# Sample sequences of the last mLSTM head spread into the branch stage, and a new order inside that stage

**Trace summary.** One profiled execution on the slowest core, in us unless ns is written; L12 is line 12 of the kernel. 1 busy time (PEld: TensorE's weight loads), 2 busy tenths in 40 slices (PEclk: granted clock), 3 DMA queues, 4 the chain that ended last, 5 costly groups with the idle time before them and its releaser, 6 DMA issues.

```text
span 2774.7 us, 36179 instructions; the slowest of 8 cores (2714.3 to 2774.7 us)
## 1 busy us (share of the span) xinstructions
PE 2371.3 (85%) x13106; PEld 1212.3 (44%) x13266; DVE 752.4 (27%) x1452; ACT 614.5 (22%) x896; POOL 53.8 (2%) x104
## 2 busy tenths in 40 slices
PE   0787987847999799988999799795599999999898
PEld 0553544423444344433444344332366566666443
DVE  0421122210124422244222522335122121212133
ACT  0422224410123321332213321233101111110111
POOL 0000010000000000000000000000000000000000
PEclk9998999978999999999999999896799999999987
DMA  9476876451366365664556545654555747555832
GB/s 194 141 180 140 160 136 101 75 106 54 73 169 179 127 188 126 176 180 136 173 141 175 167 145 128 199 213 132 116 126 113 165 92 154 123 118 122 171 129 114
DMA packets 72952, 392.27 MB, mean 141 GB/s; under 512 B 8888, under 2 KB 15160, under 8 KB 43070
## 3 DMA queue, kind: packets, MB, share of 16 engines
q0 software_dynamic: 15296, 136.08, 29.3%
q1 hardware_dynamic: 57486, 253.87, 26.7%
HBM read 428.80 MB, written 97.65 MB: 190 GB/s over the span
## 4 chain that ended last, share of the span: by engine, by line
PE 71%; DMA 14%; DVE 5%; issue 4%; ACT 2%; SPq 2%; another core or an unknown queue 2%; DVEq 0%; ACTq 0%; POOL 0%; POOLq 0%
PE ps L434 65%; DMA s_C0f<-sC 3%; DMA s_hpl<-hps 2%; DVE s_C0f L1373 2%; PE ps L772 2%; DMA s_yt<-yin 2%; DMA Cs<-s_C0f 1%; DMA mv<-s_kvf 1%; PE ps L441 1%; PE ps L778 1%; DVE s_gbc L1358 1%; DMA s_W<-w_out 1%; DMA np_<-s_nst 1%; DMA yin<-s_yfc 1%
## 5 line engine op out<-in xcount | busy, mean ns | idle before, releaser
L434 PE MATMUL ps<-s_W,s_hT 128*128 128x512 bf16 x3076 | 709.8, 385 | 43.9 <-ACT s_ea L939 17.2
L434 PE MATMUL ps<-s_hT,s_W 128*128 128x384 bf16 x3456 | 595.0, 328 | 8.7 <-DVE s_hT L1090 4.3
L434 PEld LDWEIGHTS ps<-s_W,s_hT 128*128 128x128 bf16 x3168 | 307.3, 99 | 413.8 <-issue 75.9
L434 PEld LDWEIGHTS ps<-s_hT,s_W 128*128 128x128 bf16 x3456 | 338.6, 98 | 239.0 <-issue 20.4
L434 PE MATMUL ps<-s_W,s_hpl 128*128 128x512 bf16 x997 | 255.3, 413 | 89.2 <-DMA s_hpl<-hps 85.2
L434 PE MATMUL ps<-s_yt,s_W 128*128 128x384 bf16 x1536 | 274.4, 327 | 31.0 <-DMA s_yt<-yin 31.0
L1373 DVE SCALAR_TENSOR_TENSOR s_C0f<-s_C0f,s_dsall,ps 128x512 f32<-128x512 f32 x256 | 174.2, 743 | 207.3 <-PE ps L778 155.8
L434 PEld LDWEIGHTS ps<-s_yt,s_W 128*128 128x128 bf16 x1536 | 150.4, 98 | 131.7 <-issue 33.1
L434 PEld LDWEIGHTS ps<-s_W,s_hpl 128*128 128x128 bf16 x1024 | 103.9, 104 | 224.1 <-issue 130.6
L1057 ACT ACTIVATE s_bs<-ps 128x384 bf16<-128x384 f32 x144 | 70.7, 491 | 571.8 <-PE ps L434 571.7
L434 PE MATMUL ps<-s_W,s_mT 128*128 128x512 bf16 x564 | 147.4, 430 | 9.0 <-DMA s_W<-w_out 6.1
(11 more groups left out here) (223 smaller groups left out, 1434.5 us busy)
## 6 DMA issues: line engine op xcount, KB each, us to landing
s_W<-w_in POOLq DMA_DIRECT2D x40, 2048.0 KB, 19.1
s_C0f<-sC SPq DMA_DIRECT2D x64, 1024.0 KB, 6.0
Cs<-s_C0f SPq DMA_DIRECT2D x64, 1024.0 KB, 5.3
s_yt<-yin SPq DMA_DIRECT2D x24, 768.0 KB, 6.3
s_yt<-yin SPq DMA_DIRECT2D x12, 1536.0 KB, 11.3
s_hpl<-hps SPq DMA_DIRECT2D x32, 512.0 KB, 3.9
s_xt<-xm SPq DMA_DIRECT2D x9, 1024.0 KB, 5.3
s_yt<-xm SPq DMA_DIRECT2D x9, 1024.0 KB, 4.8
```

The lines of the kernel that those rows point to most:

```text
L434: ins = pe.matmul(out, lhsT=lhs[n], rhs=rhs[n], start=(n == 0), stop=(n == len(lhs) - 1))
```

**Starting point.**

| what | value |
|---|---|
| time, median of 3 runs | 2764.8 us (2763.09 to 2766.91) |
| profiled execution | 2776.27 us, span 2774.7 us, slowest core |
| mean granted TensorE clock by core | 0.941 to 0.956 |
| TensorE busy | 2371.3 us (85%) |
| VectorE, ScalarE busy | 752.4 us (27%), 614.5 us (22%) |
| TensorE idle before products with yt tiles, ended by their loads | 31.0 us |
| TensorE idle before output products, ended by the loads of w_out | 6.1 us |
| loads of weights from w_in: 40 of 2048 KB | median 19.1 us from issue to landing |

**Reference program.**

```python
def mlstm_chunk_step(carry, inp):            # per head, chunks of at most 128 tokens
    ...
    s = einsum('bhtd,bhsd->bhts', q, k) * dw
    num = einsum('bhts,bhsd->bhtd', s, v) + inter_w[..., None] * einsum('bhvk,bhtk->bhtv', C0, q)
    ...
    C_new = decay[..., None, None] * C0 + einsum('bhs,bhsv,bhsk->bhvk', w, v, k)

def mixer_layer(...):
    h = rmsnorm(x, g_pre)
    proj = h @ w_in                           # split into pv pz q k v o z i f cq cz ga gb gc
    ...
    ya = (pa.astype(dt) * silu(pz)) @ w_br_pool              # K = 1024
    yb = (sigmoid(o) * hb.astype(dt) * silu(z)) @ w_br_mlstm # K = 2048
    yc = (cross_attn(cq, mem_k, mem_v) * silu(cz)) @ w_br_mem # K = 1024
    merged = sigmoid(ga) * ya + sigmoid(gb) * yb + sigmoid(gc) * yc
    y = x + rmsnorm(merged @ w_out, g_post)
```

**Patch.** The step list now goes on into the branch stage: all twelve gate groups of a branch (`g`), then all twelve branch groups (`b`). The 16 units of the last head are spread from `pre` of that head to the second gate group of tokens of the second branch. The branches run in the order pool, memory, mLSTM; the two short branch weights (K = 1024) lie in one slot. The first two `yt` tiles are loaded when the last head's `pre` step comes, and each later one when the branch groups two tiles earlier are done. Gate results stay in 12 buffers in place of 4; tiles are moved so that what the branch stage needs early doesn't lie on what the last head still uses. The additions keep their number.

```diff
-BRANCHES = (("wbp", 0, 8, "ga"), ("wbm", 8, 16, "gb"), ("wbc", 24, 8, "gc"))
+BRANCHES = (("wbp", 0, 8, "ga"), ("wbc", 24, 8, "gc"), ("wbm", 8, 16, "gb"))
...
+    groups = [(tg, dc) for tg in range(NG) for dc in range(4)]
+    for db in range(4):
+        for bi in range(3):
+            s += [("g", db, bi, tg, dc) for tg, dc in groups] + [("b", db, bi, tg, dc) for tg, dc in groups]
...
-        last = s.index(("q", h + 1, 2, 0)) if h < 3 else len(s)
+        last = s.index(("q", h + 1, 2, 0) if h < 3 else ("g", 0, 1, 1, 0))
         part, n = [], 0
-        beats = [k for k in range(first, last) if s[k][0] in ("fk", "fv", "proj", "q", "num")]
+        beats = [k for k in range(first, last) if s[k][0] in ("fk", "fv", "proj", "q", "num", "g", "b")]
...
-        hkeys = [(a, db) for db in range(4) for b in BRANCHES for a in (b[0], b[3])]
-        for n, k in enumerate(hkeys):
-            wslot[k] = n % 4
+        hkeys = [(n, db) for db in range(4) for n in ("ga", "wbp", "gc", "wbc", "gb", "wbm")]
+        n = 0
+        for k in hkeys:
+            if k[0] == "wbc":
+                wslot[k] = wslot[("wbp", k[1])]
+            else:
+                wslot[k] = (1, 0, 2, 3)[n % 4]
+                n += 1
         okeys = [("out", c) for c in range(4)]
         for k in okeys:
             wslot[k] = k[1]
         loads = [0] * 5
         for k in wkeys + hkeys + okeys:
             s = wslot[k]
+            if k[0] == "wbc":
+                wbefore[k] = wbefore[("wbp", k[1])]
+                held[s] = k
+                continue
...
+            return w[:, 0:8, :] if k[0] == "wbp" else w[:, 8:16, :] if k[0] == "wbc" else w
...
+                def branch_bank(db, bi):
+                    return nxt("p", 4) if db == 0 and bi < 2 else nxt("e", 8)
+                def branch_gate(db, bi, tg, dc):
+                    wk = (BRANCHES[bi][3], db)
+                    if tg == 0 and dc == 0:
+                        pe.wait_ge(*landed(wk))
+                    b = take(("g", db, bi, tg, dc), branch_bank(db, bi))
+                    group(ps[b][:, 0:TG], [w_tile(wk)[:, k, dc * 128:(dc + 1) * 128] for k in range(KC)],
+                          [hT[:, k, tg * TG:(tg + 1) * TG] for k in range(KC)]).then_inc(s_full[b], 1)
+                    wlast[wk] = ("g", db, bi, tg, dc)
+                def branch(db, bi, tg, dc):
+                    wn, kc0, nk, _ = BRANCHES[bi]
+                    wk = (wn, db)
+                    u = (db * 3 + bi) * NG + tg
+                    ys = yt_tiles(u, nk)
+                    if tg == 0 and dc == 0:
+                        pe.wait_ge(*landed(wk))
+                    if dc == 0:
+                        pe.wait_ge(s_yt[u % 2], 16 * (u // 2 + 1))
+                    b = take(("b", db, bi, tg, dc), branch_bank(db, bi))
+                    group(ps[b][:, 0:TG].rearrange("p (i t) -> p i t", i=NG), [w_tile(wk)[:, k, dc * 128:(dc + 1) * 128] for k in range(nk)],
+                          [ys[:, :, k, :] for k in range(nk)]).then_inc(s_full[b], 1)
+                    wlast[wk] = ("b", db, bi, tg, dc)
...
-                for u, db, bi, tg in branch_groups():
...
-                        group(ps[b][:, 0:TG], [W[sg][:, k, dc * 128:(dc + 1) * 128] for k in range(KC)],
-                        group(ps[b][:, 0:TG].rearrange("p (i t) -> p i t", i=NG), [W[sw][:, k, dc * 128:(dc + 1) * 128] for k in range(nk)],
...
+                    elif op == "g":
+                        _, db, bi, tg, dc = step
+                        if db or bi:
+                            act.wait_ge(*drained(("b", db - (bi == 0), (bi - 1) % 3, tg, dc)))
+                        b = bank(step)
+                        act.wait_ge(*full(step))
+                        act.activation(out=bs[tg * 4 + dc][:], in_=ps[b][:, 0:TG], func=AF.Sigmoid).then_inc(s_drn[b], 1)
...
-                for k in hkeys[0:2]:
-                    w_load(k)
-                pool.wait_ge(s_c0s[0], 16 * 32)
-                pool.wait_ge(s_c0s[1], 16 * 32)
-                pool.wait_ge(*drained(("nums", 3)))
-                pool.wait_ge(*drained(("nU", 3, 7)))
-                pool.wait_ge(*full(("ym", 3, 7)))
-                for k in hkeys[2:]:
+                for k in hkeys:
+                    if k == ("gc", 0):
+                        pool.wait_ge(*drained(("nU", 3, 7)))
+                        pool.wait_ge(*drained(("num", 3, 7)))
+                    elif k == ("gb", 0):
+                        pool.wait_ge(s_nso, 16 * 4)
+                        pool.wait_ge(s_ys, 16 * 4)
                     w_load(k)
...
+                def yt_load(u):
+                    bi, tg = u // NG % 3, u % NG
+                    _, kc0, nk, _ = BRANCHES[bi]
+                    if u == 2 * NG:
+                        sp.wait_ge(s_ym[0], 16 * 16)
+                        sp.wait_ge(s_ym[1], 16 * 16)
+                        sp.wait_ge(s_ys, 16 * 4)
+                    sp.dma_start(out=yt2[u % 2][:, 0:NG * nk * 128].rearrange("p (i n) -> p i n", i=NG),
+                                 in_=yin[tg * NG:(tg + 1) * NG, :, kc0 * 128:(kc0 + nk) * 128].rearrange("i p n -> p i n")).then_inc(s_yt[u % 2], 16)
...
+                    elif op == "pre" and h == 3:
+                        sp.wait_ge(*full(("fn", 3)))
+                        yt_load(0)
+                        yt_load(1)
+                    elif op == "b" and step[4] == 3:
+                        u = (step[1] * 3 + step[2]) * NG + step[3]
+                        if u + 2 < 36:
+                            sp.wait_ge(*full(step))
+                            yt_load(u + 2)
...
-                sp.wait_ge(s_ym[0], 16 * 16)
-                sp.wait_ge(s_ym[1], 16 * 16)
-                sp.wait_ge(s_ys, 16 * 4)
-                sp.wait_ge(s_npo, 16 * 4)
-                sp.wait_ge(s_nso, 16 * 4)
                 sp.wait_ge(s_cpo, 16 * 4)
-                sp.wait_ge(s_c0s[0], 16 * 32)
-                sp.wait_ge(s_c0s[1], 16 * 32)
-                before = [None] * 2
-                for u, db, bi, tg in branch_groups():
-                    _, kc0, nk, _ = BRANCHES[bi]
-                    if before[u % 2] is not None:
-                        sp.wait_ge(*full(before[u % 2]))
-                    before[u % 2] = ("b", db, bi, tg, 3)
-                    sp.dma_start(out=yt2[u % 2][:, 0:NG * nk * 128].rearrange("p (i n) -> p i n", i=NG),
-                                 in_=yin[tg * NG:(tg + 1) * NG, :, kc0 * 128:(kc0 + nk) * 128].rearrange("i p n -> p i n")).then_inc(s_yt[u % 2], 16)
```

More of the change, by code:

```diff
@@ L90, in mix_steps, with late_steps @@
     return s + [("av", 8), ("yc", 8)]
-def head_steps():
+def late_steps():
     s = []
@@ L217, in build @@
         wpg = alloc(low, "wpg", [128, 8, 256], BF16)
-        R3 = alloc(low, "R3", [128, 4, NT + 1, 512], BF16)
+        R3 = alloc(low, "R3", [128, 4, NT, 512], BF16)
         R3f = R3[:].rearrange("p a b c -> p (a b c)")
@@ L222, in build @@
         psbc = R3f[:, 12288:14336].bitcast(F32)
-        gmb = R3f[:, 15360:19456].bitcast(F32)
+        gmb = R3f[:, 14336:18432].bitcast(F32)
         mid = ExitStack()
@@ L226, in build @@
         cqT = alloc(mid, "cqT", [128, 8, NT * 128], BF16)
+        pvprev = alloc(mid, "pvprev", [128, 2, 512], BF16)
         mx4 = alloc(mid, "mx4", [128, 4, 16], F32)
@@ L243, in build @@
         aTt = [alloc(two, "aTt%d" % i, [128, 1024], BF16) for i in range(2)]
-        ot = alloc(two, "ot", [128, 1024], BF16)
+        ot = [alloc(two, "ot%d" % i, [128, 1024], BF16) for i in range(2)]
         yfc = [alloc(two, "yfc%d" % i, [128, 1024], BF16) for i in range(2)]
@@ L251, in build @@
         Cb = [alloc(hds, "Cb%d" % i, [128, 4, 512], BF16) for i in range(2)]
+        hpl = [alloc(hds, "hpl%d" % i, [128, D], BF16) for i in range(4)]
+        kpp = alloc(hds, "kpp", [128, 8, 512], BF16); vpp = alloc(hds, "vpp", [128, 8, 512], BF16)
+        by = [alloc(hds, "by%d" % i, [128, 512], BF16) for i in range(2)]
+        yfm = [alloc(hds, "yfm%d" % i, [128, 512], BF16) for i in range(2)]
+        bz = yfm
+        sx = alloc(hds, "sx", [128, 3, 2, 512], BF16)
         C0f = [alloc(hds, "C0f%d" % i, [128, 2048], F32) for i in range(2)]
@@ L255, in build @@
         kj = [alloc(hds, "kj%d" % i, [128, 512], BF16) for i in range(2)]
-        hpl = [alloc(hds, "hpl%d" % i, [128, D], BF16) for i in range(4)]
-        kpp = alloc(hds, "kpp", [128, 8, 512], BF16); vpp = alloc(hds, "vpp", [128, 8, 512], BF16)
-        by = [alloc(hds, "by%d" % i, [128, 512], BF16) for i in range(2)]
         wpgf = wpg[:].rearrange("p a b -> p (a b)")
@@ L261, in build @@
         by_s = wpgf[:, 1024:1536]; yfs = wpgf[:, 1536:2048]; nj = by_s
-        bz = [alloc(hds, "bz%d" % i, [128, 512], BF16) for i in range(2)]
-        yfm = [alloc(hds, "yfm%d" % i, [128, 512], BF16) for i in range(2)]
         n0 = bandb[0:16].rearrange("p a b -> p (a b)").bitcast(F32)
@@ L271, in build @@
         end = ExitStack()
```

(118 more changed lines are left out.)

**Effect.** About level: a run takes 0.48% more time than it did.

The changed kernel takes 2779.4 us against 2763.6 us before, medians of 17 runs each. The ratio is 1.0048, with a 95% interval of 1.0030 to 1.0067: slower by half a per cent.

The account below looks back on a forecast made before the run. It took TensorE to wait first and work flat out afterwards where the change acts. Gains of 54 us against losses of 78, shaded to about 15 us slower, gave 2780 us, range 2728 to 2822.

Parts of the forecast that it names:

- TensorE no longer waits for the last head's stores and the first yt tile: After the last head: 31.0 us idle before yt products goes, with some 4 us of low clock; gain about 33 us.
- Fewer units: Before and in the chunk recurrence: state loads relieved, two or three units leave the recurrence; gain about 15 us together.
- Output weights earlier: Before the output products: output weights get free slots earlier, cutting the wait; gain about 6 us.
- Yt stalls: Branch stage: third tile loads late, about 9 us in seven or eight phases, 1.5 in four memory phases; loss about 70 us.
- Units outrun their state loads among the branch groups: Branch stage: units among branch groups, at 1.30 us a step, outrun their loads; loss another 8 us.
- The strongest way to the other side: Branch stage: yt loads arrive near medians, stalls some 15 us, time about 2735 us; chance 0.35 for faster by over 0.2%.
- the rival theory: Branch stage, set up for the experiments: units' 1 MB state loads collide with weights and cause the loss; no chance given.

**Why the prediction was right, and where its terms were off.**

The prediction was 2780 us, and 2779.4 were measured. **The main cause is the one it named: with all gates ahead of all branch products, the third yt tile of a branch is loaded too late.** A branch reads its input in three such tiles through two buffers, so the third load starts only when the products with the first tile are done, and TensorE stood 30 to 38 us by core before the loads of yt tiles, beside some 13 us that its products took longer behind these stalls. With gates and branch products back in turn, tile by tile, and all else as changed, the kernel took 0.9848 of the time before (2705 and 2709 us), about 55 us less than with the change (1.0048); the stalls were 0 to 5.2 us. With gates first, but the third tiles of the short branches loaded early, it took 0.9945 (2738.5 us).

What the prediction said, point by point:

- *TensorE no longer waits for the last head's stores and the first yt tile: 33 us with the low clock.* Right. That wait was 28.7 to 35.9 us by core before, and there is none for a yt tile at that place after.
- *Fewer units (sample sequences of the head, each with a state of 1 MB to load) ahead of the recurrence, two or three fewer in it: 15 us.* The sign was right, the size too small. These stretches got 40 us shorter (217 to 185, 70 to 62). That isn't all gain, as some 12 us of it are six units' work, which is now done in the branch stage. What the sum priced too low is the relief of the state loads: waits for states ahead of the first numerator were 12 to 15 us by core before, 0.5 us after, and 22 to 25 us with the spread taken back alone. That kernel was slower than the change by 0.9% (1.0135 against 1.0048), about 24 us, of which a part is longer yt stalls (39.5 to 54.0 us). And no unit left the recurrence: it has two before and two after, and all six come from the stretch ahead of it (14 there before, 8 after). With the spread taken back the recurrence took 67 us; what gave the rest of its 8 us stays open.
- *Output weights earlier: 6 us.* Right: the wait for them, 2.8 to 6.3 us by core, is gone, and the output projection takes 125 us in place of 130 to 133 on six of the eight cores.
- *Yt stalls of about 9 us in seven or eight phases and 1.5 us in four memory phases: 70 us.* This term was mis-sized. The stalls were 30 to 38 us by core: 5.2 to 5.8 us in pool phases, 2.5 to 3.1 us in mLSTM phases, 0.5 to 1.3 us in three memory phases and 5.7 us in the last one, beside a load of w_out (the figures of one core, whose first pool and last mLSTM phase had none). The 9 us came from a load of 18.24 us with two weight loads of 2 MB in flight. After the change a pool phase has one, and the load takes 10.04 to 10.69 us against 5.2 us of cover. An mLSTM phase has two, but they start some 10 us ahead of the yt load, which takes 12.5 to 12.9 us against 10.4 us of cover. What TensorE lost besides, some 13 us of longer busy time (655.3 us against 641.8 for the same products with gates and branch products in turn) at a granted clock of 0.96 instead of 0.99 of 2.4 GHz, wasn't in this term at all.
- *Units outrun their state loads among the branch groups: 8 us.* Also mis-sized, the other way: 14 to 24 us, and the largest part elsewhere than thought. One wait of 10.0 to 16.7 us falls among the first gates. Its state load was issued at 1924 us, behind the head's last stores on the same queue and 3 us after two weight loads, and took 22.56 us against a median of 6.3. Which of the two held it up wasn't tried.

So the mechanism was right, but that the total was met within a microsecond is luck: the stalls were taken too large by some 35 us, the clock and the state wait too small by some 25, and the gain of the spread too small by some 10; and the sum of the terms, 24 us slower, had been shaded to 15 by judgement.

The strongest way to the other side, yt loads near their medians and a time of 2735 us, was half true. In the memory branch they mostly were (6.17 us), and stalls there were about a microsecond. In the mLSTM branch they were 1.2 to 1.6 us above the median of before (11.3). In the pool branch the weights kept it from happening. The Trainium skill, "DMA: Bandwidth & Descriptors", section "Queues, rings and completion order", says that each DMA engine takes turns between the queue rows that have work for it, a packet at a time. The trace agrees as far as one weight load goes: 10.04 us for a yt tile beside it, 6.17 us without. It doesn't show an even split in general, since 18.24 us were seen with two weight loads queued.

That the spread itself was no loss (the rival theory) is shown, for this order of steps, by taking it out, which made the kernel slower. The early loads, the slots and the order of the branches were not taken back one by one; with all of them kept and only the tiles back in turn the kernel was faster than before by 1.5%, so together with the spread they are a gain.

**What to carry to other kernels.**

When steps are put in a new order, count again what lies between the issue of each load and its use: buffers that were deep enough with long work between tiles (15.6 us here) are too few once short work follows on short work (5.2 us), though the loads themselves change far less (a short one's median was 6.3 us before and 6.1 after, a long one's 11.3 and 12.7). Take the load's time with the traffic that the same step sets off, as a freed weight slot starts its next load just then. And half-used buffers are room for the missing tile: two short tiles in one buffer, and so an earlier load of the third, won 1% here with the order of the products unchanged.

**What was not expected of the hardware.**

A stall of TensorE can cost more than its length. After 5.81 us of idle the next 32 products took 6.87 us in place of 5.36: the granted clock was at 1.00 when the stall began, at 0.50 (1.2 GHz) in its last 3 us and for some 3 us of products behind it, and then at 1.00 again. After 1.29 us of idle 32 products took the usual 5.36 us at 1.00. The slices of 50 us with a stall above 5 us had a granted clock of 0.93 to 0.97, those with stalls near 1 us 1.00. Some of the 3 us stalls also had slow products behind them (13.39 us and 12.13 us for 64, in place of 10.56, in the kernel with the short tiles loaded early). Over the branch stage this added some 13 us to 33 us of yt waits. That is an estimate from one execution each: 655.3 us of busy time with the change against 641.8 for the same products with gates and branch products in turn, where the wait for states was no smaller.
